# Weights and states laid out by the host in load order, one 4 KB row per partition and transfer

### What does this kernel compute?

```python
def gla_mixer(h, s0, w_in, w_a_up, b_a_up, g_onorm, w_out):   # w_in 1024 x 3088, w_out 1024 x 1024
    q, k, v, gate, a_low = jnp.split(h @ w_in, ...)           # 512, 512, 1024, 1024, 16 wide
    log_a = log_sigmoid(a_low @ w_a_up + b_a_up) / 16
    o, s_new = gla_chunked(q, k, v, log_a, s0, chunk)         # state: 4 heads of 128 x 256
    o = rmsnorm(o, g_onorm) * silu(gate)
    return o @ w_out, s_new

def cmlp_mixer(h, w_in, ln_g, ln_b, w_spatial, b_spatial, w_out):  # w_in 1024 x 3072, w_out 1024 x 1024
    u, v, gate = jnp.split(h @ w_in, 3, axis=-1)
    v = layernorm(v, ln_g, ln_b)
    mixed = einsum('gts,bnsgd->bntgd', tril(w_spatial), v) + b_spatial
    return (u * mixed * silu(gate)) @ w_out, v
```

### What does the change do?

The host packs the weights of each layer into 32 blocks of 128 x 1024 in the order of the loads, the low-rank columns into a 128 x 128 array, and the states with the partition dimension first. Each transfer then reads or writes one contiguous row of 4 KB per partition (512 B for the low-rank columns), where a weight piece had two runs of 2 KB per partition, a state four of 1 KB. Sizes, order, waits and buffers of the transfers stay. The core of the diff:

```diff
-    st_d = din("st", [16, H, DK, DV])
-    gwin_d = din("gla_w_in", [D, GW])
+    st_d = din("st", [16, DK, H * DV])
+    wA_d = din("w_gla", [32, 128, 1024])
+    alow_d = din("w_alow", [128, 128])
-    gwout_d = din("gla_w_out", [D, D])
-    cwin_d = din("cmlp_w_in", [D, 3 * D])
+    wB_d = din("w_cmlp", [32, 128, 1024])
-    cwout_d = din("cmlp_w_out", [D, D])
-    stp_d = dout("stp", [H, DK, DV])
-    sts_d = dout("sts", [16, H, DK, DV])
+    stp_d = dout("stp", [DK, H * DV])
+    sts_d = dout("sts", [16, DK, H * DV])
...
     def wA_src(n):
         if n == 8:
-            return gwin_d.rearrange("(k p) n -> p k n", p=128)[:, :, 3072:3088]
-        m = n - (n > 8)
-        src = gwin_d if m < 24 else gwout_d
-        c0, kp = m % 24 // 4 * 512, m % 4
-        return src.rearrange("(k p) n -> p k n", p=128)[:, 2 * kp:2 * kp + 2, c0:c0 + 512]
+            return alow_d
+        return wA_d[n - (n > 8)]
...
-            sp.dma_start(out=wA_stage(n), in_=wA_src(n)).then_inc(wA_in[n % 4], 16)
+            sp.dma_start(out=wstage[0][:, 0:128] if n == 8 else wstage[n % 4], in_=wA_src(n)).then_inc(wA_in[n % 4], 16)
...
-            sp.dma_start(out=wB_stage(m), in_=wB_src(m)).then_inc(wB_in[m % NWB], 16)
+            sp.dma_start(out=wstageB[m % NWB], in_=wB_d[m]).then_inc(wB_in[m % NWB], 16)
...
-            sp.dma_start(out=Sb[bq % NSB][:, :, :], in_=st_d[bq].rearrange("h d v -> d h v")).then_inc(Sb_in[bq % NSB], 16)
+            sp.dma_start(out=stage_blk[:, bq % NSB, :], in_=st_d[bq]).then_inc(Sb_in[bq % NSB], 16)
...
-            sp.dma_start(out=sts_d[bq].rearrange("h d v -> d h v"), in_=Sb[bq % NSB][:, :, :]).then_inc(Sb_out[bq % NSB], 16)
+            sp.dma_start(out=sts_d[bq], in_=stage_blk[:, bq % NSB, :]).then_inc(Sb_out[bq % NSB], 16)
...
-        sp.dma_start(out=stp_d.rearrange("h d v -> d h v"), in_=Sst[:, :, :]).then_inc(stp_out, 16)
+        sp.dma_start(out=stp_d, in_=flat(Sst)).then_inc(stp_out, 16)
...
+def _pack(w_in, w_out):
+    w = np.concatenate([w_in, w_out], axis=1)
+    return np.ascontiguousarray(w.reshape(4, 2, 128, 8, 512).transpose(3, 0, 2, 1, 4).reshape(32, 128, 1024))
...
-        m["st"] = np.ascontiguousarray(state_gla[0, 16 * c:16 * (c + 1)])
+        m["st"] = np.ascontiguousarray(state_gla[0, 16 * c:16 * (c + 1)].transpose(0, 2, 1, 3).reshape(16, DK, H * DV))
```

More of the change, by code:

```diff
@@ L378, in wA_scale @@
         return (ngq if m < 4 else vecT if m < 24 else GON8)[:, 2 * kp:2 * kp + 2]
[L380 to L383, removed]
     def wB_dst(m):
@@ L1488 @@
     shared = {
-        "gla_w_in": f(gla_w_in)[0], "gla_w_a_up": f(gla_w_a_up)[0], "gla_b_a_up": f(gla_b_a_up).reshape(1, 512),
-        "gla_w_out": f(gla_w_out)[0], "cmlp_w_in": f(cmlp_w_in)[0], "cmlp_ln_g": f(cmlp_ln_g).reshape(D),
+        "w_gla": _pack(f(gla_w_in)[0][:, 0:3 * D], f(gla_w_out)[0]), "w_cmlp": _pack(f(cmlp_w_in)[0], f(cmlp_w_out)[0]),
+        "w_alow": np.ascontiguousarray(f(gla_w_in)[0][:, 3 * D:].reshape(8, 128, 16).transpose(1, 0, 2).reshape(128, 128)),
+        "gla_w_a_up": f(gla_w_a_up)[0], "gla_b_a_up": f(gla_b_a_up).reshape(1, 512),
+        "cmlp_ln_g": f(cmlp_ln_g).reshape(D),
         "cmlp_ln_b": f(cmlp_ln_b).reshape(D), "cmlp_w_spatial": f(cmlp_w_spatial)[0],
-        "cmlp_w_out": f(cmlp_w_out)[0], "norm_final": f(norm_final).reshape(D),
+        "norm_final": f(norm_final).reshape(D),
         "vecrows": np.ascontiguousarray(vecrows), "consts": consts, "mq": mq,
@@ L1506 @@
     y_sample = np.concatenate([outs[c]["y"][:128].reshape(16, 8, D) for c in range(NCORES)], axis=0)
-    st_p = np.stack([outs[c]["stp"] for c in range(NCORES)], axis=0)[None]
-    st_s = np.concatenate([outs[c]["sts"] for c in range(NCORES)], axis=0)[None]
+    st_p = np.stack([outs[c]["stp"].reshape(DK, H, DV).transpose(1, 0, 2) for c in range(NCORES)], axis=0)[None]
+    st_s = np.concatenate([outs[c]["sts"].reshape(16, DK, H, DV).transpose(0, 2, 1, 3) for c in range(NCORES)], axis=0)[None]
     v_s = np.concatenate([outs[c]["vs"].reshape(16, 8, D) for c in range(NCORES)], axis=0)[None]
```

### Where does the old version spend its time?

One profiled execution on the slowest core, in us unless ns is written; L12 is line 12 of the kernel. 1 busy time (PEld: TensorE's weight loads), 2 busy tenths in 40 slices (PEclk: granted clock), 3 DMA queues, 4 the chain that ended last, 5 costly groups with the idle time before them and its releaser, 6 DMA issues.

```text
span 823.0 us, 12446 instructions; the slowest of 8 cores (814.8 to 823.0 us)
## 1 busy us (share of the span) xinstructions
PE 652.5 (79%) x3658; PEld 321.5 (39%) x3658; DVE 476.3 (58%) x872; ACT 384.0 (47%) x735; POOL 38.3 (5%) x111
## 2 busy tenths in 40 slices
PE   0646676857999999999998643379999999999984
PEld 0212232423555545455554321134444444444431
DVE  2343865726666666666667641256666766676664
ACT  2255445123555555555555541445445544454431
POOL 0000000000000000000000000001111111111110
PEclk9956696977999999999999867579999999999997
DMA  8679445565800000000002558400000100010001
GB/s 257 177 231 299 152 124 164 174 204 158 277 1 2 1 1 1 2 1 2 1 1 78 179 183 261 143 27 26 27 27 26 52 26 27 26 53 26 27 27 76
DMA packets 42291, 73.00 MB, mean 89 GB/s; under 512 B 3276, under 2 KB 20706, under 8 KB 42227
## 3 DMA queue, kind: packets, MB, share of 16 engines
q1 hardware_dynamic: 42227, 72.21, 27.2%
HBM read 53.86 MB, written 18.35 MB: 88 GB/s over the span
## 4 chain that ended last, share of the span: by engine, by line
PE 25%; DVE 22%; DMA 20%; issue 14%; ACT 12%; POOL 3%; SPq 2%; DVEq 1%; ACTq 1%; POOLq 0%
PE ps L494 20%; DMA sts<-main 8%; DMA main<-gla_w_in 5%; DVE main L1340 3%; DMA main<-cmlp_w_out 3%; DVE main L1357 2%; ACT main L874 2%; DVE main L1325 2%; DVE main L1363 2%; DVE main L1320 2%; DVE main L1178 2%; ACT L849 2%; PE ps L488 2%; DMA main<-gla_w_out 2%; DVE main L1374 2%
## 5 line engine op out<-in xcount | busy, mean ns | idle before, releaser
L494 PE MATMUL ps<-main 128*128 128x512 bf16 x2176 | 520.5, 396 | 28.6 <-DVE main L1035 11.8
L494 PEld LDWEIGHTS ps<-main 128*128 128x128 bf16 x2176 | 213.3, 101 | 305.3 <-issue 90.5
L488 PE MATMUL ps<-main 128*128 128x128 bf16 x680 | 53.1, 228 | 63.8 <-ACT main L957 29.3
L488 PEld LDWEIGHTS ps<-main 128*128 128x128 bf16 x680 | 44.6, 102 | 80.4 <-issue 72.9
L997 ACT ACTIVATE main<-main 128x512 f32<-128x512 f32 x34 | 21.4, 629 | 78.9 <-DVE main L1363 74.2
L1166 DVE SCALAR_TENSOR_TENSOR main<-main,ps 128x256 f32<-128x256 f32 x60 | 24.8, 476 | 49.8 <-PE ps L590 49.8
L849 ACT ACT_TABLE_LOAD x17 | 21.8, 1283 | 56.3 <-PE ps L494 56.3
L973 ACT ACTIVATE main<-main 128x512 f32<-128x512 f32 x34 | 25.8, 806 | 45.0 <-DVE main L1333 45.0
L1325 DVE BATCH_NORM_STATS2 main<-main 128x6 f32<-128x512 f32 x34 | 23.5, 690 | 30.6 <-ACT main L966 30.6
L802 ACT ACTIVATE main<-main 128x512 bf16<-128x512 f32 x32 | 21.3, 714 | 42.5 <-DMA main<-gla_w_in 35.5
L1035 DVE TENSOR_TENSOR main<-main 128x1024 bf16<-128x1024 f32 x16 | 19.4, 1223 | 35.0 <-DMA main<-gla_w_in 23.4
(11 more groups left out here) (124 smaller groups left out, 790.9 us busy)
## 6 DMA issues: line engine op xcount, KB each, us to landing
main<-gla_w_in SPq DMA_DIRECT2D x24, 512.0 KB, 7.2
main<-cmlp_w_in SPq DMA_DIRECT2D x24, 512.0 KB, 4.8
main<-x SPq DMA_DIRECT2D x17, 512.0 KB, 8.4
y<-main SPq DMA_DIRECT2D x17, 512.0 KB, 2.6
main<-st SPq DMA_DIRECT2D x16, 512.0 KB, 4.3
sts<-main SPq DMA_DIRECT2D x16, 512.0 KB, 5.1
main<-gla_w_out SPq DMA_DIRECT2D x8, 512.0 KB, 7.0
main<-cmlp_w_out SPq DMA_DIRECT2D x8, 512.0 KB, 7.1
```

The source lines that it names most:

```text
L488: last = pe.transpose(out=ps_bf[:, kt * 128:(kt + 1) * 128], in_=src[:, kt * 128:(kt + 1) * 128], identity=ident_bf[:, :])
L494: last = pe.matmul(ps[:, 0:512], lhsT=hT[:, kt, :], rhs=w3[:, kt, c0:c0 + 512], start=(kt == 0), stop=(kt == 7))
```

### What were the times without the change?

| | |
|---|---|
| median of 3 runs | 824.86 us (824.48 to 827.8) |
| profiled execution | 824.75 us, span of its slowest core 823.0 us (cores 814.8 to 823.0) |
| PE / DVE / ACT / POOL busy | 79% / 58% / 47% / 5% of the span |
| chain that ended last | PE 25%, DVE 22%, DMA 20%, issue 14%, ACT 12% |
| DMA | 73.00 MB in 42291 packets, of these 20706 under 2 KB |
| GLA weight piece, issue to landing | 7.2 us (median of 24) |
| CMLP weight piece | 4.8 us (median of 24) |
| state load / state store | 4.3 us / 5.1 us (medians of 16) |

### Did it help?

The edit saved 1.2% of the run time.

The changed kernel took 815.91 us (median of 4 runs, 812.97 to 817.43) against 824.67 us before (824.17 to 827.8): a ratio of 0.9882, 95% interval 0.9845 to 0.9919. The kernel is 8.8 us faster, where 23 us were forecast; 815.91 lies just outside the range. In some executions the cores of one die, sometimes of both, show a lower granted clock (0.77 to 0.89 where the others have 0.91 to 0.94) and the time is longer; all times told here are of the others.

The account below looks back on a forecast made before the run. The prediction took the kernel to wait for transfers where the change acts and run at TensorE's pace in between. Savings of 6 + 10 + 7 = 23 us off 825 gave 802 us, 8 times in 10 between 788 and 815.

Parts of the forecast that it names:

- bytes move about 15% faster: All changed transfers: 4 KB rows at 346 GB/s per DMA share, against 296 for weights and 302 for states.
- The term of 6 us: GLA weights, 32 to 85 us: landings of about 40 us shorten by 15%, 6 us.
- a transfer on its own loses more: a 4 KB-row store lands in 2.6 us, a state store in 5.1: State stores: short rows cost a lone transfer more than 15%; beside a load a store should land in about 3.7 us.
- The engines only 0.59 busy: a latency: Sample states, 109 to 182 us: each store must land before the next load is issued, a pace of 5.6 us.
- The term of 10 us: Sample states, 109 to 182 us: 0.8 us saved on each of 13 states, 10 us.
- The floor of 4.5 us: Sample states: prompt work in the same rounds, DVE busy 39 of 65 us, keeps the pace near 4.5 us.
- 15% is 5 us, the short store gives 2 more: CMLP weights, 449 to 530 us: 15% of about 33 us of landings, plus 2 us from a 6.3 us state store.
- 7 us: CMLP weights, 449 to 530 us: total saving forecast from faster landings and the shorter state store.
- the three stretches named: GLA weights (32 to 85 us), sample states (109 to 182), CMLP weights (449 to 530): savings of 6, 10 and 7 us.
- The rival of the prediction: Eight cores already draw what memory gives, 4 KB rows spread worse, landings grow by a tenth: 833 us; slower given 0.03.

### Why the prediction missed

The direction was right, the size was not: 23 us were forecast, 8.8 came. The main cause of the measured outcome is that the waits were for bytes, those of the memory that two cores share and those of the load ahead in the queue, and rows of 1 and 2 KB already moved them nearly as fast as 4 KB. The eight cores' rate in the window of the GLA weights was 2299 GB/s before and 2332 after; over all kernels measured, 2232 to 2299 with rows of 1 or 2 KB and 2329 to 2355 with 4 KB. The landing of a state store went from 5.1 to 5.0 us. The 8.8 us are some 6% of about 150 us in which the chain waited for transfers: in the profiled executions 2.1 us in the GLA weights, 3.8 in the states, 3.0 in the CMLP weights. Each half of the change put back alone agrees: the weights' rows alone bring 0.56%, the states' 0.36%.

**The rate of 4 KB rows (step that failed: "bytes move about 15% faster").** The forecast took loads of x, the input, at 346 GB/s and a DMA share of 1.00 as what 4 KB rows give, against 296 for the 2 KB rows of the weights. But 346 was core 0 while its neighbour, core 1, drew only 158. With both cores of that pair loading x, the same rows moved 315 and 307. And the pairs showed it in the window of the weights before the change: one core high, one low, sums of 560 to 583 GB/s in all four pairs. Over all kernels that load their weights from memory, a core with its engines busy moved 355 GB/s per busy share beside a quiet neighbour and 310 beside a busy one: the 15% were the neighbour's, not the rows'. Copying the GLA weights from SBUF, in the same 4 KB rows, gave 380 GB/s per busy share instead of 313 and ended the stretch 10 us earlier, so the limit was the memory and not the engines or the rows. The term of 6 us measured 2.1. Two cores that share a memory is also what the Trainium skill says (HBM Reference, Specifications (TRN2)): the two cores of a domain share its bandwidth, about 358 GB/s each. The trace agrees that they share; its 622 GB/s for a pair at a share of 0.98 to 1.00 is 311 each, less than the page's figure. The Trainium skill gives 512 B as the least transfer for line rate (DMA: Bandwidth & Descriptors, Specifications). Taken for the length of a row, the runs agree but for some 3%, by which 4 KB rows lead 1 and 2 KB ones.

**The state store (step that failed: "a transfer on its own loses more: a 4 KB-row store lands in 2.6 us, a state store in 5.1").** The forecast had a state store beside a load land in 3.7 us; it landed in 5.0. The two stores differ in more than the rows: the store of y, the kernel's result, has the queue to itself, the state store is issued 0.4 us behind a load of the same size on the same engines. With that load cut to a sixteenth, the state store landed in 2.7 us; issued ahead of the full load, in 3.2 to 3.5; behind it, in 5.0. So of the 2.5 us between the two stores, 2.3 (5.0 less 2.7) are the load ahead. Row length alone is small: the store of y took 2.9 us in 1 KB rows and 2.6 in 4 KB. "The engines only 0.59 busy: a latency" was read rightly as to the waiting: 0.59 of a pace of 5.6 us is 3.3 us in which about a megabyte moves at 302 GB/s, and for 2.3 us the engines stand. But the 3.3 us belong to load and store together, and longer rows hardly shorten them (303 GB/s per busy share after). The term of 10 us measured 3.8, of which 12 times 0.12 us are SP's own issues (0.37 and 0.46 us before, 0.33 and 0.38 after). The term is uncertain by itself: kernels that differ only elsewhere give 2 to 5 us. The floor of 4.5 us that the forecast put under the pace followed from no row (DVE's 39 of 65 us are 3.4 of each 5.6) and was not what held it: with the loads cut the pace reached 4.1.

**The CMLP weights (step that failed: "15% is 5 us, the short store gives 2 more").** These stretches gave 1.6 and 1.9 us, and with the weights in 1 KB rows they took 52.9 and 19.5 us, hardly more than the 51.7 and 18.9 with 4 KB: here too the rows are worth little. That the memory limits these stretches as it does the GLA weights was not tried; their engines are busy only for about 0.6 of the time. The store of the prompt's state did not get shorter (6.34 us in the chain before, 6.30 after; 5.9 and 6.4 us to the next load as medians of the cores): it too is issued right behind weight loads, though no run took these away. 7 us became 3.0.

**What held.** The forecast left the compute from 225 to 449 and from 530 us on as it was, and it did not change (245.1 and 247.0 us between the same issues in both kernels); the three stretches named were the only ones that gained. The rival of the prediction, that eight cores already draw what the memory gives, was right as a mechanism for the GLA weights; its other half, landings that grow, did not happen.

Not tried: one core of a pair idle while the other loads, since all eight run the same program. That the limit is shared by the pair rests on the windows in which one core happened to be quiet, and that it is the memory on the copies from SBUF.

### What carries over to other kernels?

Before you take a rate as what a row length or a queue can give, look at what the neighbouring core drew in the same microseconds, and compare transfers that stand in the same place of the queue: landing times hold whatever was issued ahead. Lengthening rows of 1 and 2 KB to 4 KB was worth some 6% of the time spent waiting for transfers, and 1% of the kernel. In a chain of load, work and store through few buffers, look at the order of the issues too: the store that frees a buffer, issued ahead of the load that was in front of it, brought another 7 us (808.52 after 815.91), nearly as much as the whole new layout. It also meant that the issuing engine no longer stood waiting for a store it had just issued.

### What did the runs show of the hardware?

- The two cores of a pair take from each other: 269 and 307, 273 and 310, 306 and 254, 265 and 315 GB/s in the same window, with sums of 560 to 583. At a DMA share above 0.9 a core moved 355 GB/s per busy share beside a neighbour under 200, 310 beside one over 280.
- DMA busy share is not distance from the engines' limit: at a share of 0.93 and 313 GB/s per busy share the engines were waiting on memory; from SBUF they moved 380.
- A transfer of half a megabyte that is alone lands in 2.6 to 2.7 us with 4 KB rows and 2.9 to 3.8 with 1 KB rows; directly behind another one in the queue, in about 5.
- The issue of a state store on SP takes 0.46 us with four rows per partition and 0.38 with one.
